# Attention scores as half-row products, one key-value head each, in place of a block-diagonal operand

**Profile.** How to read it: one execution, slowest core, us unless ns; L and a number is a source line. 1 busy time by engine, 2 the same in 40 slices (tenths; PEclk the granted TensorE clock), 3 DMA queues, 4 the chain that set the end, 5 groups by cost and what they waited for, 6 DMA issues and landing times.

```text
span 489.9 us, 7956 instructions
## 1 busy us (share of the span) xinstructions
PE 440.4 (90%) x3093; PEld 304.1 (62%) x3093; DVE 250.1 (51%) x597; ACT 156.5 (32%) x355; POOL 91.9 (19%) x156
## 2 busy tenths in 40 slices
PE   6999899999999999999999989799999999998200
PEld 5879799887999678778888868333333433433000
DVE  4877715378568436776756468333312112111086
ACT  6664540375244653832413230111011111111021
POOL 4239100201000001010100023201211122122044
PEclk9999999999999999999999995999999999999755
DMA  8905401303000940051011099999999999950394
GB/s 299 224 16 174 172 9 26 146 1 137 36 2 9 255 153 1 22 173 44 0 44 66 1 349 418 343 415 343 397 372 399 424 413 417 416 212 34 122 343 180
DMA packets 31823, 93.18 MB, mean 190 GB/s; under 512 B 8969, under 2 KB 12177, under 8 KB 25649
## 3 DMA queue, kind: packets, MB, share of 16 engines
q1 hardware_dynamic: 27728, 82.81, 46.4%
q0 software_dynamic: 4064, 9.97, 5.3%
HBM read 85.75 MB, written 11.80 MB: 199 GB/s over the span
## 4 chain that ended last, share of the span: by engine, by line
PE 78%; DVE 10%; DMA 6%; ACT 3%; issue 1%; POOL 1%; SPq 0%; POOLq 0%; DVEq 0%; ACTq 0%
PE ps L2085 17%; PE ps L2064 8%; PE ps L1733 8%; PE ps L1735 7%; PE ps L1734 7%; PE ps L1946 3%; PE ps L2039 3%; PE ps L1948 3%; PE ps L1947 3%; DMA pair<-y_pairs 2%; DVE x L1664 2%; PE ps L1971 2%; DMA h_rows<-s_buf 1%; PE ps L1779 1%; ACT s_buf L927 1%
## 5 line engine op out<-in xcount | busy, mean ns | idle before, releaser
L2085 PE MATMUL ps<-we_gu,xT 128*32 128x512 f32 x768 | 84.9, 594 | 0.7 <-ACT xT L1038 0.6
L2085 PEld LDWEIGHTS ps<-we_gu,xT 128*32 128x32 f32 x768 | 24.5, 110 | 52.3 <-issue 50.2
L1733 PE MATMUL ps<-hT_hi,w_hi 128*128 128x288 f32 x160 | 48.5, 303 | 1.6 <-DVE w_lo_q L1108 0.8
L2064 PE MATMUL ps<-we_d,hhT 128*32 128x512 f32 x384 | 43.5, 592 | 1.3 <-DVE hhT L1649 1.3
L1640 DVE TENSOR_TENSOR hh<-sg,ps 128x256 f32<-128x256 f32 x12 | 5.1, 421 | 70.3 <-ACT sg L1054 70.3
L1733 PE MATMUL ps<-w_hi,hT_hi 128*128 128x512 f32 x96 | 38.8, 405 | 0.1
L1734 PE MATMUL ps<-w_lo,hT_hi 128*128 128x512 f32 x96 | 37.5, 390 | 0.0
L1733 PEld LDWEIGHTS ps<-hT_hi,w_hi 128*128 128x128 f32 x160 | 30.1, 188 | 5.0 <-issue 2.5
L1054 ACT ACTIVATE sg<-ps 128x256 f32<-128x256 f32 x12 | 4.6, 384 | 86.6 <-PE ps L2085 86.6
L2064 PEld LDWEIGHTS ps<-we_d,hhT 128*32 128x32 f32 x384 | 13.0, 110 | 29.0 <-issue 29.0
L854 ACT ACTIVATE w_hi<-ring,g_col 128x512 fp32r<-128x512 f32 (+1 forms) x48 | 28.7, 678 | 0.1
(11 more groups left out here) (389 smaller groups left out, 957.7 us busy)
## 6 DMA issues: line engine op xcount, KB each, us to landing
we_gu<-in_w_gate SPq DMA_DIRECT2D x16, 1024.0 KB, 9.2
we_gu<-in_w_up SPq DMA_DIRECT2D x16, 1024.0 KB, 11.0
we_d<-in_w_down SPq DMA_DIRECT2D x16, 1024.0 KB, 10.5
ring<-in_w_in SPq DMA_DIRECT2D x4, 2048.0 KB, 7.9
pair<-y_pairs SPq DMA_DIRECT2D x8, 512.0 KB, 7.6
ring<-in_w_in SPq DMA_DIRECT2D x3, 1024.0 KB, 8.2
x_first<-in_x_p SPq DMA_DIRECT2D x4, 512.0 KB, 9.8
x<-in_x_p SPq DMA_DIRECT2D x4, 512.0 KB, 3.7
```

The costliest lines, as they stand in the source:

```text
L1733: pe.matmul(out, stationary[0], moving[0], start=c == 0, stop=False)
L2064: last = pe.matmul(ps[cols, 4 + 2 * (b % 2) + half, :], hhT[:, f, cols], we_d[u][:, f, 512 * half:512 * half + 512], start=f == 0, stop=f ...
L2085: last = pe.matmul(ps[cols, 0, :], xT[:, c, cols], we_gu[u][:, :, c, :], start=c == 0, stop=c == KC - 1)
```

**Timings so far.**

- three timed executions: 492.34, 493.43, 495.17 us, median 493.43 us
- span of the profiled execution: 489.9 us, 7956 instructions
- TensorE matmul: 440.4 us busy, 90%
- TensorE weight load: 304.1 us, 62%, overlapping the matmuls
- VectorE, ScalarE, GpSimd: 250.1, 156.5, 91.9 us
- the chain that ended last: 78% TensorE, 10% VectorE, 6% DMA, 3% ScalarE, 1% GpSimd
- copies into `qbd` (L732, GpSimd): 18, 8.0 us in all

**Computes.**

```python
proj = h @ w_in
qb = q.reshape(bsz, nc, cq, A_KV_HEADS, A_GROUP, A_HEAD_DIM)      # nc chunks of cq = 64; 2, 4, 64
s = jnp.einsum('bcqhgd,bckhd->bhgcqk', qb, kw,
               preferred_element_type=jnp.float32) * (A_HEAD_DIM ** -0.5)
...
s = s - slopes[:, :, None, None, None] * dist
s = jnp.where(valid[:, None, :], s, -jnp.inf)
sink_l = sink.astype(jnp.float32).reshape(A_KV_HEADS, A_GROUP)[None, :, :, None, None, None]
m = jnp.maximum(jnp.max(s, axis=-1, keepdims=True), sink_l)
p = jnp.exp(s - m)
denom = jnp.sum(p, axis=-1, keepdims=True) + jnp.exp(sink_l - m)
o = jnp.einsum('bhgcqk,bckhd->bcqhgd', (p / denom).astype(vw.dtype), vw)
```

**Change tried.**

`qbd` and GpSimd's copies are gone. `qa` is laid out by pair of heads and chunk, with the 64 frames of two heads side by side, [128, 2, 9, 128], and the scores take it as it lies: for each of two pairs j and each key-value head b, a product over the 64 rows of b alone, of 128 query columns, into bank 2 + b. Partitions 0 to 63 of the scores then hold the even heads and 64 to 127 the odd ones, so the slopes, the sinks and the slices of the probabilities are regrouped. The sinks come in by one transfer in place of two and GpSimd sorts them. The query groups are split 320 + 256 frames in place of 288 + 288, at a chunk's border.

```diff
+def head_of(g, par):
+
+    return 2 * g + par
+
+
+def q_tokens(half):
+
+    whole = (NCHUNK + 1) // 2 * CHUNK
+    return slice(whole, TOK) if half else slice(0, whole)
+
+
 def v_slots(c):
...
         b_route = place("b_route", [P, NG + NE])
         sink_bc = place("sink_bc", [P, GROUP])
+        sink_all = place("sink_all", [P, HEADS])
         stats = place("stats", [P, 6, 8])
...
         V = place("V", [P, 6, KVW])
         bias = place("bias", [P, GROUP, WINDOW + CHUNK])
-        qbd_at = cursor[0]
-        qbd = place("qbd", [P, 2, GROUP, P])
+        masks_at = cursor[0]
+        mask_made = place("mask_made", [P, 2 * GROUP, P])
         s_buf = place("s_buf", [P, 2, GROUP, 2 * P])
...
         x_first = at("x_first", [P, NT, D], F32, x_first_at)
         w_lo_q = at("w_lo_q", [P, KC, 512], F32R, x_first_at)
-        qa = at("qa", [P, GROUP, TOK], F32, gg_at)
+        qa = at("qa", [P, GROUP // 2, NCHUNK, P], F32, gg_at)
 
 
         hT_both = at("hT_both", [P, KC, 2 * DEC], F32R, wo_at)
         wo_raw = at("wo_raw", [P, KC, 512], F32, x_at)
         wo_hi = [(wo_hi_top, 2),
-                 (at("wo_hi_q", [P, 2, 512], F32R, qbd_at), 2),
+                 (at("wo_hi_q", [P, 2, 512], F32R, masks_at), 2),
                  (at("wo_hi_p", [P, 2, 512], F32R, pt_at + 2 * GROUP * P * 4), 2),
...
                         lb_in, 16)
             w_group(1)
-            for b in range(KV):
-                sp.dma_start(sink_bc[b * CHUNK:(b + 1) * CHUNK, :],
-                              io["sink"][b * GROUP:(b + 1) * GROUP].partition_broadcast(CHUNK)).then_inc(small_in, 16)
+            sp.dma_start(sink_all[:, :], io["sink"].partition_broadcast(P)).then_inc(small_in, 16)
             sp.dma_start(ng_bc[:, :], io["ng"].partition_broadcast(P)).then_inc(small_in, 16)
...
             chain(pool.tensor_scalar(base, base, 0.0, None, ALU.max))
             chain(pool.tensor_tensor(base, base, bias[:, 0, :], ALU.subtract))
-            for b in range(KV):
-                for m in range(GROUP):
-                    slope = 2.0 ** (-8.0 * (m + GROUP * b + 1) / HEADS)
-                    rows = slice(b * CHUNK, (b + 1) * CHUNK)
-                    chain(pool.tensor_scalar(bias[rows, m, :], base[rows, :], -slope, None, ALU.mult))
+            for par in range(2):
+                for g in range(GROUP):
+                    slope = 2.0 ** (-8.0 * (head_of(g, par) + 1) / HEADS)
+                    rows = slice(par * CHUNK, (par + 1) * CHUNK)
+                    chain(pool.tensor_scalar(bias[rows, g, :], base[rows, :], -slope, None, ALU.mult))
+            pool.wait_ge(small_in, ALL_SMALL)
+            for par in range(2):
+                rows = slice(par * CHUNK, (par + 1) * CHUNK)
+                chain(pool.tensor_copy(sink_bc[rows, :], sink_all[rows, par:HEADS:2]))
             pool.sem_inc(bias_ready, 1)
...
             pool.iota(slot_val[:, :, :, 1], pattern=[[P, NT], [0, 2]], base=-NOWHERE // 2, channel_multiplier=1,
                       allow_small_or_imprecise_dtypes=True).then_inc(consts, 1)
-
-
-            wait_emptied(pool, "q")
-            for c in range(NCHUNK):
-                if c >= 2:
-                    pool.wait_ge(scores_ready, c - 1)
-                for b in range(KV):
-                    rows = slice(b * HD, (b + 1) * HD)
-                    pool.tensor_copy(qbd[rows, c % 2, :, b * CHUNK:(b + 1) * CHUNK],
-                                     qa[rows, :, c * CHUNK:(c + 1) * CHUNK]).then_inc(qbd_ready, 1)
-
-                    pool.wait_ge(qbd_ready, KV * c + b + 1)
 
...
                                                 ALU.mult)
                 elif kind == "q":
-                    toks = slice(i % 2 * HALF, (i % 2 + 1) * HALF)
-                    ins = dve.scalar_tensor_tensor(qa[:, i // 2, toks], bank(b, HALF), float(HD) ** -0.5,
-                                                   row_scales[:, toks], ALU.mult, ALU.mult)
+                    toks, head = q_tokens(i % 2), i // 2
+                    n_toks = toks.stop - toks.start
+                    taken = qa[:, head // 2, toks.start // CHUNK:toks.stop // CHUNK,
+                               head % 2 * CHUNK:(head % 2 + 1) * CHUNK]
+                    ins = dve.scalar_tensor_tensor(
+                        taken, bank(b, n_toks).rearrange("p (c q) -> p c q", q=CHUNK), float(HD) ** -0.5,
+                        row_scales[:, toks].rearrange("p (c q) -> p c q", q=CHUNK), ALU.mult, ALU.mult)
                 else:
...
                     else:
                         m, half = ("kv".index(kind), i) if kind in "kv" else (i // 2, i % 2)
-                        cols, toks = slice(m * P, (m + 1) * P), slice(half * HALF, (half + 1) * HALF)
+                        cols = slice(m * P, (m + 1) * P)
+                        toks = q_tokens(half) if kind == "q" else slice(half * HALF, (half + 1) * HALF)
                         stationary = (hi[:, c, cols], lo[:, c, cols])
                         moving = (hT_hi[:, c, toks], h_lo(c)[:, toks])
-                        out = bank(b, HALF)
+                        out = bank(b, toks.stop - toks.start)
 
...
             def scores(c):
                 lo, hi, _, start = window(c)
-                pe.wait_ge(qbd_ready, KV * (c + 1))
                 if c == 0:
+                    wait_emptied(pe, "q")
                     wait_emptied(pe, "k")
                     pe.wait_ge(cache_taken, 1)
                 else:
                     pe.wait_ge(scores_taken, c)
-                for m in range(GROUP):
-                    last = pe.matmul(ps[:, 2 + m // 2, (m % 2) * 2 * P + lo:(m % 2) * 2 * P + hi], qbd[:, c % 2, m, :],
-                                     kT[:, start:start + hi - lo], start=True, stop=True)
+                for j in range(GROUP // 2):
+                    for b in range(KV):
+                        rows = slice(b * HD, (b + 1) * HD)
+                        last = pe.matmul(ps[:, 2 + b, j * 2 * P + lo:j * 2 * P + hi],
+                                         qa[rows, j, c, :],
+                                         kT[rows, start:start + hi - lo], start=True, stop=True)
                 last.then_inc(scores_ready, 1)
...
                     pe.wait_ge(o_taken, c)
                 def probs(part, rows, b):
-                    return pt[rows, c % 2, part, :].rearrange("p (m b q) -> p m b q", m=GROUP, b=KV)[:, :, b, :]
+                    return pt[rows, c % 2, part, b * GROUP * CHUNK:(b + 1) * GROUP * CHUNK]
 
```

More of the change, by code:

```diff
@@ L341, in program @@
         small_in = sem("small_in")
-        ALL_SMALL = 16 * (KV + 1 + 1 + NG + 2)
+        ALL_SMALL = 16 * (1 + 1 + 1 + NG + 2)
         w_in = sems("w_in", len(W_GROUPS) + 2)
@@ L352, in program @@
             sem(n) for n in ("cache_turned", "cache_taken", "qf_ready", "gg_ready"))
-        qbd_ready, scores_ready, scores_taken, negm_ready, exp_done, p_ready = (
-            sem(n) for n in ("qbd_ready", "scores_ready", "scores_taken", "negm_ready", "exp_done", "p_ready"))
+        scores_ready, scores_taken, negm_ready, exp_done, p_ready = (
+            sem(n) for n in ("scores_ready", "scores_taken", "negm_ready", "exp_done", "p_ready"))
         p_turned, pt_act, pt_dve, pv_done, o_taken = (
@@ L671, in _ @@
             chain(pool.memset(causal[0:CHUNK, CHUNK:P], 0.0))
-            made = qbd[:, 0, 0, :]
+            made = mask_made[:, 0, :]
             chain(pool.memset(made, 0.0))
             for c in range(2):
-                part = qbd[c * CHUNK:(c + 1) * CHUNK, 0, 0, c * CHUNK:(c + 1) * CHUNK]
+                part = mask_made[c * CHUNK:(c + 1) * CHUNK, 0, c * CHUNK:(c + 1) * CHUNK]
                 chain(pool.memset(part, 1.0))
@@ L684, in _ @@
                                      pattern=[[-1, P]], channel_multiplier=1))
-            chain(pool.memset(qbd[CHUNK:P, 0, 0, 0:CHUNK], 0.0))
+            chain(pool.memset(mask_made[CHUNK:P, 0, 0:CHUNK], 0.0))
             chain(pool.tensor_copy(tail_m[:, :], made))
@@ L689, in _ @@
                                      pattern=[[1, P]], channel_multiplier=-1))
-            chain(pool.memset(qbd[:, :, :, :], 0.0))
             for t in range(1, NT):
```

**Estimate beforehand.** TensorE was taken as the bound while the scores are computed: 4.3 us from seven chunks plus 0.5 from two short ones made 4.8 us, of which 4.4 was kept, giving 489.0 us, range 486.5 to 492.5 us.

**After the run.** The edit hardly moved the run time (-0.42%).

The changed kernel takes 491.76 us (median of 20 executions, 490.18 to 493.37), the kernel before 493.67 us (median of 20, 491.40 to 495.66). The medians lie 1.9 us apart; the ratio of the two is put at 0.9958 with a 95% interval of 0.9943 to 0.9973, which is 2.1 us faster, 1.3 to 2.8 us. The kernel is faster, by less than half of the 4.4 us that were forecast.

A forecast was written before the change was run, and what follows sets the result against it.

The forecast's parts named there:

- the 4.4 us that were forecast: Whole kernel: of the 4.8 us sum, 4.4 us kept, allowing for small losses at later waits.
- TensorE is the bound while the scores are computed: From 87 to 165 us only TensorE's time counts; its waits for anyone are under 0.9 us.
- the two halves of the array overlap: Score matmuls on 64 rows: 0.069 us apiece against 0.136 for full ones elsewhere, a ratio of 0.5, says the halves overlap.
- the scores of a chunk were to fall by 0.62 us: Seven chunks of 192 columns: scores fall from 1.30 to about 0.68 us each, 4.3 us in all.
- 0.5 together was forecast: Chunks of 64 and 128 columns: 0.5 us gained together, estimated from their shorter passes.
- the forecast of 4.8 us: Sum of the scores' gains: 4.3 us on seven chunks plus 0.5 on the two short ones.
- 77.14 busy us of 78: TensorE's busy time from 87 to 165 us, at a granted clock of 1.00, taken to leave under 0.9 us of waits.
- two small gains that were set to nothing: The 320 and 256 column query split and the end of GpSimd's copies in the score stretch: each given nothing.
- The likeliest case in which the kernel would get slower: Halves run one after the other, query groups cost more, GpSimd's sinks wait delays first softmax: about 496 us; slower chance 0.05.

**Why the forecast was wrong in size.**

**Right, but for one slot: TensorE is the bound while the scores are computed, and what it gains there stays.** Its lead over the kernel before grew to 2.02 us by the last chunk's scores and was 2.25 us at 290 us. In time the ratio of 0.9958 (0.9943 to 0.9973) is 2.1 us, and the medians lie 1.9 us apart (493.67 and 491.76 us).

**Right: the two halves of the array overlap.** In the changed kernel a pair of half-height matmuls of 192 columns starts every 0.163 us, the pace of single full-height ones. With all eight put on one half they started singly, a chunk's scores took 1.49 us in place of 0.85, and the kernel 495.28 us in place of 491.76. The Trainium skill, TensorEngine Tiling (Array Packing), Key Properties, says that different tiles can execute weight loads and matmuls in parallel; the trace agrees, with 7 ns between the starts of a pair.

**Wrong, and the main cause of the miss: the scores of a chunk were to fall by 0.62 us, and TensorE gains 0.31.** The forecast halved the whole 1.30 us that a chunk's eight full-height matmuls of 192 columns take, by the ratio of two groups elsewhere in the kernel, 0.069 us apiece for sixteen half-height matmuls and 0.136 for eight full-height ones. Both figures divide a stretch that holds fixed costs at its borders. Inside those groups the steps are 0.111 us for a full-height matmul and a pair of half-height ones alike, so eight steps leave 1.10 - 8 x 0.111 = 0.21 us of fixed price in the sixteen, and 1.09 - 8 x 0.111 = 0.20 us in the eight, which stand behind a short stop and ahead of half-height matmuls. As both held the same amount, the ratio hid it. A group of full-height scores between full-height work had no such price, the half-height ones pay it anew: going in 0.09 us, the second pair 0.10, going out 0.09, the second matmul behind it 0.06, together 0.34 us out of the 0.65 that the overlap saves. In the trace a chunk's scores hold TensorE for 0.85 us from their first start to the next work, where 0.68 was forecast: 0.65 for four pairs and 0.20 of the price. The other 0.15 falls on the work around them. That it is fixed and not a part of each matmul was shown by computing every score twice: a chunk went from 0.85 to 1.50 us, by exactly four pairs of 0.163, with the price unchanged, and the kernel took 495.84 us. The Trainium skill, TensorEngine Tiling (Array Packing), Key Properties, also states that a change of tiling mode drains TensorE; the trace agrees, in that the first weight load of the new kind starts 0.22 us (going in) and 0.25 us (going out) behind the start of the last matmul of the old kind, where in the kernel before, at the same two places and with one kind only, it starts within 4 ns of it. Seven chunks have 192 columns; the two short ones, of 64 and 128, gain 0.12 and 0.13 us, where 0.5 together was forecast, as they pay the same price out of a smaller saving. So the forecast of 4.8 us becomes 7 x 0.31 + 0.12 + 0.13 = 2.4 us.

**Missed: a slot in which TensorE was not the bound.** In the fifth slot TensorE waited 0.7 us for the softmax before and 1.4 us after, and its lead fell from 1.01 to 0.79 us where it should have grown by 0.31, a loss of 0.5 us. The forecast looked at 77.14 busy us of 78 and took the idle 0.86 us for next to nothing; 0.7 of it was one wait, at the end of a chain on VectorE and ScalarE that TensorE's gain on chunks 2 and 3 did not shorten. VectorE's lead in this chain was 0.60 us from the head of chunk 1's softmax on, 0.09 of it the lead that the execution had from its start, and the other 0.28 us came from VectorE being faster without GpSimd's copies: two operations, 0.14 us each. With the scores doubled, or on one half, TensorE came later to that place and the wait was gone. Moving VectorE's four weight operations behind the head of the softmax shortened it by 0.2 us only (to 1.2 us, 491.08 us in all), as they then held up its tail.

**Missed: two small gains that were set to nothing.** The query groups of 320 and 256 columns gave 0.16 us, with the split put alone into the kernel before as in the changed one. The first group is paced by its low weights, which VectorE makes: the first steps of its loop start at 54.20, 54.90 and 55.69 us before and at 54.11, 54.81 and 55.60 after, with 32 columns more. Over the whole group these cost 0.04 us, where the next group saves 0.30 and the later long ones cost that again. And GpSimd's copies were not free: put back, they stretched four VectorE operations from 2.73 to 3.01 us and one in the tail of the softmax from 0.16 to 0.32, and took 0.45 us off TensorE's lead. What they gave in the changed kernel is the 0.28 us above, already in the account of the fifth slot. The Trainium skill, SBUF — State Buffer, SBUF: two separate sides, says that a VectorE operation with two SBUF inputs and a GpSimd operation that reads SBUF lock each other out of a shared port pair; the trace agrees, as the copies too took 1.40 us in place of 0.85.

**Sum.** 0.16 of the split, 2.4 of the scores, less 0.53 at the fifth slot, makes 2.03 us; the traces give 2.02 at the last scores. By 290 us it is 2.25: 0.14 came at the transposes of the last chunk's softmax, which start 0.53 us behind the matmul ahead of them before and 0.39 after (163.81 to 164.34, 161.70 to 162.09 us), the rest in steps too small to name. The executions give 2.1 us in time, and 2.3 us in the median span (the last point below). The likeliest case in which the kernel would get slower, halves running one after the other, is what the run on one half made: 495.28 us.

**What to carry to other kernels.**

Splitting a product of full height into halves saves half of its columns' time, less a fixed price each time the array goes from one kind to the other and back, 0.34 us here; so it pays for long runs of half-height work. Putting several short groups side by side should pay the price once for all of them; no run here tries it. Read a price per matmul from the starts inside a group and count the borders by themselves, above all before scaling by a ratio. And where an engine is 99% busy, look at the one wait that makes up the rest: a gain ahead of it is lost as far as the other engines' chain doesn't move with it.

**What was new about the hardware.**

- Going from full-height to half-height matmuls and back costs part of the overlap between neighbours. Going back it is 0.25 us from the last start of one kind to the first of the other for 192 columns, where 0.163 is the pace within a kind, going in 0.22 us behind a matmul of 288 columns, where 0.13 is the pace. The second step in the new kind is long too: 0.27 us in place of 0.163 among the scores, 0.165 in place of 0.109 among the transposes.
- The halves do not keep to the order of the program. With both products of head 0 ahead of both of head 1, that is four matmuls on the lower half ahead of four on the upper, two still started 13 ns apart and the pairs kept 0.163 us. As eight on one half start singly, the second start must be that of the upper half, which had four matmuls of the lower ahead of it. The Trainium skill, TensorE: Matmul & The Clock Gate, The mechanism (in its part on packing small matmuls), says that matmuls start and end strictly in program order; here the measurement differs, and it decides.
- The time of an execution lies above its span by 1.72 to 1.85 us in the kernel before (31 executions) and by 1.99 to 2.10 us in the changed one and the four kernels made from it without GpSimd's copies (53). With the copies put back it is 1.82 us, and 1.81 in the kernel before with the split alone, one execution each. So some 0.3 us that the change costs outside of the span goes with the absence of the copies: the median span fell by 2.3 us (492.0 us over the 31 executions, 489.7 over the 20 of the changed kernel) and the median time by 1.9. What the 0.3 us are stays open.
